# Output-gate panels beside the delta rule's blocks, gain and bias of the gate stages on ScalarE, forget gate and first scores placed earlier

**Profile.** One profiled execution on the slowest core, in us unless ns is written; L12 is line 12 of the kernel. 1 busy time (PEld: TensorE's weight loads), 2 busy tenths in 40 slices (PEclk: granted clock), 3 DMA queues, 4 the chain that ended last, 5 costly groups with the idle time before them and its releaser, 6 DMA issues.

```text
span 1500.7 us, 30947 instructions
## 1 busy us (share of the span) xinstructions
PE 1418.9 (95%) x11068; PEld 1364.9 (91%) x11068; DVE 1064.4 (71%) x1663; ACT 912.9 (61%) x1522; POOL 422.0 (28%) x432
## 2 busy tenths in 40 slices
PE   6989988999999999999999899999998989999997
PEld 6889978999999999999998789999998868999997
DVE  7776745888857978888479758665476665866557
ACT  5623244655685466556876767557765786555874
POOL 4122000642403416424036007321055021722004
PEclk9989998999999999999999999999998999999999
DMA  5422213456554564565654325555644613565662
GB/s 204 141 83 85 71 43 109 144 163 185 179 190 143 170 184 153 168 184 180 196 155 154 93 84 176 182 183 175 202 140 144 189 63 100 183 188 176 192 186 85
DMA packets 62725, 226.00 MB, mean 151 GB/s; under 512 B 6960, under 2 KB 8240, under 8 KB 62640
## 3 DMA queue, kind: packets, MB, share of 16 engines
q1 hardware_dynamic: 61776, 221.87, 47.4%
q10 hardware_dynamic: 864, 3.01, 0.6%
HBM read 223.80 MB, written 1.05 MB: 150 GB/s over the span
## 4 chain that ended last, share of the span: by engine, by line
PE 62%; DVE 21%; ACT 6%; issue 6%; POOL 3%; DMA 1%; DVEq 1%; SPq 0%; ACTq 0%
PE bank L404 16%; PE bank L405 16%; PE bank L406 16%; DVE w_lo L1641 8%; DVE cv L2002 2%; POOL h L2348 1%; ACT w_hi L1078 1%; DVE x_lo L1680 1%; DVE r L1739 1%; DVE tg L1704 1%; DVE tu L1704 1%; ACT unused L1065 1%; PE bank L447 1%; DVE r L1684 1%; POOL h L2346 1%
## 5 line engine op out<-in xcount | busy, mean ns | idle before, releaser
L404 PE MATMUL bank<-x_hi,w_hi 128*128 128x258 f32 (+5 forms) x2096 | 607.5, 290 | 25.5 <-DVE w_lo L1641 11.1
L406 PE MATMUL bank<-x_hi,w_lo 128*128 128x258 f32 (+5 forms) x2096 | 598.3, 285 | 0.0
L405 PE MATMUL bank<-x_lo,w_hi 128*128 128x258 f32 (+5 forms) x2096 | 598.0, 285 | 0.0
L404 PEld LDWEIGHTS bank<-x_hi,w_hi 128*128 128x128 f32 x2096 | 400.4, 191 | 34.3 <-issue 18.4
L1641 DVE TENSOR_TENSOR w_lo<-raw,w_hi 128x1024 fp32r<-128x1024 f32 x299 | 395.4, 1337 | 45.0 <-ACT w_hi L1078 30.7
L405 PEld LDWEIGHTS bank<-x_lo,w_hi 128*128 128x128 f32 x2096 | 401.1, 191 | 0.4
L406 PEld LDWEIGHTS bank<-x_hi,w_lo 128*128 128x128 f32 x2096 | 400.8, 191 | 0.0
L1078 ACT ACTIVATE w_hi<-raw 128x1024 fp32r<-128x1024 f32 x299 | 313.6, 1053 | 118.2 <-PE bank L406 101.9
L1639 DVE SCALAR_TENSOR_TENSOR w_lo<-raw,negmean,w_hi 128x1024 fp32r<-128x1024 f32 x120 | 155.5, 1298 | 146.3 <-ACT w_hi L1076 145.4
L404 PE MATMUL bank<-a_hi,w_hi 128*128 (+2 forms) x704 | 198.3, 282 | 5.3 <-DVE w_lo L1639 5.3
L406 PE MATMUL bank<-a_hi,w_lo 128*128 (+2 forms) x704 | 198.1, 281 | 0.0
(11 more groups left out here) (440 smaller groups left out, 2257.1 us busy)
## 6 DMA issues: line engine op xcount, KB each, us to landing
raw<-w SPq DMA_DIRECT2D x419, 512.0 KB, 3.7
h<-h SPq DMA_DIRECT2D x2, 544.0 KB, 6.7
out<-h SPq DMA_DIRECT2D x8, 128.0 KB, 1.9
T<-cs ACTq DMA_DIRECT2D x1, 960.0 KB, 4.5
con_b<-cb ACTq DMA_DIRECT2D x1, 712.0 KB, 4.2
smx<-pin ACTq DMA_DIRECT2D x1, 512.0 KB, 5.1
con_g<-ca ACTq DMA_DIRECT2D x1, 421.5 KB, 8.1
prm<-par ACTq DMA_DIRECT2D x1, 202.0 KB, 4.7
```

The source lines that it names most:

```text
L404: pe.matmul(o, wh, xh, start=first, stop=False)
L405: pe.matmul(o, wh, xl, start=False, stop=False)
L406: return pe.matmul(o, wl, xh, start=False, stop=last)
```

**Old kernel.**

| | before |
|---|---|
| median of 3 runs | 1502.22 us (1500.52 to 1502.37) |
| the profiled execution | 1502.62 us, span 1500.7 us |
| granted TensorE clock, mean | 0.978 |
| busy: TensorE / VectorE / ScalarE / GpSimd | 95% / 71% / 61% / 28% |
| chain that ended last | TensorE 62%, VectorE 21%, ScalarE 6%, issue 6%, GpSimd 3% |

**Computes.**

```python
# gated delta rule, 8 heads of 128
qkv = jax.nn.silu(causal_dwconv(qkv, conv_w))
beta = jax.nn.sigmoid(b_raw)
g = -jnp.exp(a_log) * jax.nn.softplus(a_raw + dt_bias)
o = chunk_gated_delta_rule(q, k, v, g, beta)     # a triangular solve in each chunk, then
                                                 # v_new = u - w @ state; o = q_g @ state + qk @ v_new
                                                 # state = state * exp(g_last) + k_dec^T @ v_new
o = o * lax.rsqrt(jnp.mean(o * o, -1) + RMS_EPS) * norm_w
o = (o * jax.nn.silu(z)) @ w_out

# forgetting attention, 16 heads of 64
dcum = lax.cumsum(jax.nn.log_sigmoid(f_logit + b_f), axis=1)
logits = q @ k^T * FOX_DIM ** -0.5 + dcum[t] - dcum[s]
o = softmax(causal(logits)) @ v

# end of each of the last two layers ("gate stage")
x = layer_norm_2(DEEPNORM_ALPHA * x + swiglu(x, ...), ln2_g, ln2_b)
x = x + jax.nn.sigmoid(x @ ple_w_gate + ple_b_gate) * (p @ ple_w_proj)
```

**Modification.**

- Delta rule: the z panels stand together, five beside the gram matrices and three within the substitution; the last four q panels and the eight v panels go into the three levels, four in each; none is left in the recurrence. The gates' matmuls come one panel later, and the sigmoid of beta is computed on ScalarE by exp and ln, without VectorE's add and reciprocal. Value transposes of the second four heads come behind `vn0`.
- Gate stages: GpSimd only multiplies by `rstd`; gain and bias move to ScalarE, and weight parts are taken ahead of the gating.
- Forgetting layer: the gate panel and the first q panel are multiplied tile by tile together; the gate's function is spread over the q and k panels; the scores of the first two heads come ahead of the second half of the values, their exponents under it.

```diff
-_SIZES = [("ba", 1), ("kq", 16), ("z0", 5), ("v", 8), ("z1", 3), ("a_out", 8), ("up0", 2 * FT), ("down0", FT), ("b_in", 24), ("b_out", 8),
+_SIZES = [("ba", 1), ("kq", 12), ("z", 8), ("qv", 12), ("a_out", 8), ("up0", 2 * FT), ("down0", FT), ("b_in", 24), ("b_out", 8),
...
+            def pair_by_tile(u0, N, x_set, x):
+
+                for k in range(KT):
+                    pe.wait_ge(S("x_ready"), X_LO_BEFORE[x_set] + k + 1)
+                    c = slice(k * P, k * P + P)
+                    for u in (u0, u0 + 1):
+                        if k == 0:
+                            start_unit(u, u)
+                        mm = three(acc[u % RING][:, 0:N], w_hi[:, u % RING, c], w_lo[:, u % RING, c], x[0][:, k, 0:N], x[1][:, k, 0:N], k == 0, k == KT - 1)
+                        if k == KT - 1:
+                            mm.then_inc(S("unit_done"), 1)
...
-            k0, q0, z0, v0, z1 = U["kq"], U["kq"] + 8, U["z0"], U["v"], U["z1"]
-            panels(k0, 4, L)
+            k0, q0, z0, qv = U["kq"], U["kq"] + 8, U["z"], U["qv"]
...
             pe.matmul(o[:, 384:512], C("ones", slice(64, 72)), wide_a[64:72, :], start=False, stop=True).then_inc(filled("gates"), 1)
-            panels(k0 + 4, 1, L)
+            panels(k0 + 5, 1, L)
             pe.wait_ge(S("g_parts"), 1)
             decay(1)
             decay(2)
             decay(3)
...
-                    panels(q0 + 3 + b, 1, L)
-
-            panels(z0, 1, L)
+                    panels(z0 + b - 1, 1, L)
+
+            panels(z0 + 4, 1, L)
             pe.wait_ge(S("own_set"), 1)
             pe.wait_ge(S("sub_in"), 16)
             for j in range(SUB - 1):
                 sub_rows(j)
-                if j in (3, 7, 11, 14):
-                    panels(z0 + 1 + j // 4, 1, L)
+                if j in (3, 7, 11):
+                    panels(z0 + 5 + j // 4, 1, L)
...
             for lv in LEVELS:
                 for g in range(3):
                     first_product(lv, g)
-                panels(v0 + 3 * lv - 12, 2 if lv == 6 else 3, L)
+                panels(qv + 4 * lv - 16, 4, L)
                 for g in range(3):
...
-            square_sums("ss_q", slice(0, L))
             turned("kt0", [packed[:, 0, :]])
             for i in range(2):
                 turned(f"kt{i + 1}", [kqv[:, hd, CHUNK[1]] for hd in heads_of(i)])
+            pe.wait_ge(S("q_squared"), 8)
+            square_sums("ss_q", slice(0, L))
             decayed_q(1)
             decayed_q(2)
             pe.wait_ge(S("kqv_silu"), 20)
             for c in range(2):
                 turned(f"vt{c + 1}", [kqv[:, 16 + hd, CHUNK[c + 1]] for hd in heads_of(0)])
+            pe.wait_ge(S("packed"), 2)
+            turned("vt0", [packed[:, 1, :]])
             decayed_q(3)
             decayed_q(4)
-            pe.wait_ge(S("kqv_silu"), 24)
-            for c in range(2):
-                turned(f"vt{c + 3}", [kqv[:, 16 + hd, CHUNK[c + 1]] for hd in heads_of(1)])
-            pe.wait_ge(S("packed"), 2)
-            turned("vt0", [packed[:, 1, :]])
-
             was_read(pe, "vt0")
             for g in range(3):
                 was_read(pe, f"ty6.{g}")
             o = take("vn0")
             pe.matmul(o[:, 0:P], Y[:, 0, :], v_beta[:, 0, :], start=True, stop=True).then_inc(filled("vn0"), 1)
+            for c in range(2):
+                turned(f"vt{c + 3}", [kqv[:, 16 + hd, CHUNK[c + 1]] for hd in heads_of(1)])
             pe.wait_ge(S("v_spread"), 1)
             was_read(pe, "kt2")
...
             k_times_state(1, state1)
-            panels(z1, 1, L)
             solved(1)
...
             k_times_state(2, state2)
-            panels(z1 + 1, 1, L)
             solved(2)
             now = q_times_state(2, state2)
-            panels(z1 + 2, 1, L)
             for i in range(2):
...
-            panels(U["f_f"], 1, SEQ, "ple", (yp_hi, yp_lo))
-            panels(U["f_qk"], 16, SEQ, None, (yp_hi, yp_lo))
-            for g in range(2):
-                pe.wait_ge(S("acc_used"), U["f_v"] + 2 * g - 2)
-                tokens(U["f_v"] + 4 * g, KT, yp_hi, yp_lo, v_banks(g))
-                if g == 0:
-                    mean_of_h(6, SEQ)
+            pair_by_tile(U["f_f"], SEQ, "ple", (yp_hi, yp_lo))
+            panels(U["f_qk"] + 1, 9, SEQ, None, (yp_hi, yp_lo))
+            mean_of_h(6, SEQ)
+            panels(U["f_qk"] + 10, 6, SEQ, None, (yp_hi, yp_lo))
+            pe.wait_ge(S("acc_used"), U["f_v"] - 2)
+            tokens(U["f_v"], KT, yp_hi, yp_lo, v_banks(0))
             pe.wait_ge(S("dn_ready"), 1)
             pe.wait_ge(S("sel_set"), 1)
+            pe.wait_ge(S("acc_used"), U["f_v"])
+            for hd in range(2):
+                scores_fox(hd).then_inc(S("sm_scores"), 1)
+            tokens(U["f_v"] + 4, KT, yp_hi, yp_lo, v_banks(1))
             pe.wait_ge(S("hm_set"), 7)
             o_base[0] = 8
             softmax_heads(16, 8, scores_fox, lambda i, hd: v_f[:, i, hd // 8, (hd % 8) * 64:(hd % 8) * 64 + 64])
...
-            A(gt[top, 0, :], ba[top, 0:L], ACT.Exp, scale=-1.0).then_inc(S("gate_act"), 1)
+            A(gt[0:64, 0, :], ba[0:64, 0:L], ACT.Copy).then_inc(S("gate_act"), 1)
             A(gt[low, 0, :], ba[low, 0:L], ACT.Abs, bias=one_of(0, "dt_bias")[low]).then_inc(S("gate_act"), 1)
             act.wait_ge(S("gate_act"), 2)
-            A(gt[low, 1, :], gt[low, 0, :], ACT.Exp, scale=-1.0).then_inc(S("gate_act"), 1)
+            A(gt[:, 1, :], gt[:, 0, :], ACT.Exp, scale=-1.0).then_inc(S("gate_act"), 1)
             act.wait_ge(S("gate_act"), 3)
-            A(gt[low, 1, :], gt[low, 1, :], ACT.Ln, bias=1.0).then_inc(S("gate_act"), 1)
+            A(gt[:, 1, :], gt[:, 1, :], ACT.Ln, bias=1.0).then_inc(S("gate_act"), 1)
             A(exp_a[low, :], one_of(0, "a_log")[low], ACT.Exp).then_inc(S("gate_act"), 1)
+            act.wait_ge(S("gate_act"), 5)
+            act.wait_ge(S("rows_zero"), 1)
+            A(rows_a[top, :], gt[top, 1, :], ACT.Exp, scale=-1.0).then_inc(S("gate_act"), 1)
             ahead(U["ba"], U["ba"])
...
+                def gain_and_bias(k):
+                    act.wait_ge(S("ln_h1"), KT * (4 + 2 * i) + k + 1)
+                    A(h[:, k, 0:SEQ], h[:, k, 0:SEQ], ACT.Identity, bias=par_col(f"ln_b{n}", k), scale=par_col(f"ln_g{n}", k)).then_inc(S("ln_h"), 1)
+
                 for m in range(KT):
                     u = gate + m
                     act.wait_ge(S("unit_done"), u + 1)
+                    if m < KT - 1:
+                        ahead(u, u)
                     if m >= 2:
                         act.wait_ge(S("ple_h"), KT * i + m - 1)
-                    ahead(u, u)
-                    if i == 0 and m >= 2:
-                        y_copy(m - 2)
+                        if i == 0:
+                            y_copy(m - 2)
                     act.wait_ge(S("gate_t"), KT * i + m + 1)
                     A(sl[:, m % 2, 0:SEQ], tu[:, m % 2, 0:SEQ], ACT.Sigmoid, bias=wbs[:, m % 2:m % 2 + 1]).then_inc(S("gate_s"), 1)
+                    if m == 0:
+                        gain_and_bias(0)
+                    if m < KT - 1:
+                        gain_and_bias(m + 1)
...
+                if j == 1:
+                    act.preload_act_table_set("natural_log_exp_and_others")
+                    act.wait_ge(S("acc_used"), U["f_f"] + 1)
+                    A(fl[0:16, 1, :], fl[0:16, 0, :], ACT.Abs).then_inc(S("f_act"), 1)
+                elif j == 2:
+                    act.wait_ge(S("f_act"), 1)
+                    A(fl[0:16, 1, :], fl[0:16, 1, :], ACT.Exp, scale=-1.0).then_inc(S("f_act"), 1)
+                elif j == 3:
+                    act.wait_ge(S("f_act"), 2)
+                    A(fl[0:16, 1, :], fl[0:16, 1, :], ACT.Ln, bias=1.0).then_inc(S("f_act"), 1)
+                elif j == 9:
                     act.wait_ge(S("dcum"), 1)
                     act.wait_ge(S("fox_zero"), 1)
                     A(dn[0:16, :], fl[0:16, 4, :], ACT.Copy).then_inc(S("dn_hi"), 1)
+                elif j == 10:
+                    mean_read(6, SEQ)
+            for g in range(2):
                 for j in range(4):
                     u = U["f_v"] + 4 * g + j
                     act.wait_ge(S("unit_done"), u + 1)
                     ahead(u, u)
+                    if g == 1 and j < 2:
+                        exponents(8 + j)
                 act.wait_ge(S("acc_used"), U["f_v"] + 4 * g)
                 for half in range(2):
                     A(v_f[:, half, g, :], v_banks(g)[half][:, :], ACT.Copy).then_inc(S("acc_used"), 2)
...
-            link(V.tensor_scalar(gt[top, 1, :], gt[top, 0, :], 1.0, None, ALU.add))
+            link(v)
             V.tensor_tensor(rows_r[96:128, 0, :], gt[64:96, 0, :], rows_r[64:96, 0, :].bitcast(F32), ALU.subtract).then_inc(S("g_parts"), 1)
             conv(1)
-            link(V.reciprocal(rows_a[top, :], gt[top, 1, :]))
+            dve.wait_ge(S("gate_act"), 6)
...
+            def next_z(i):
+                ahead(U["z"] + i, U["z"] + i)
+
             matrix(0)
```

(168 more changed lines are left out.)

25 lines of the change are left out of this document (4 added, 21 removed).

**Outcome.** New time over old: 0.9815, so faster.

| | before | after |
|---|---|---|
| median | 1501.37 us (1499.73 to 1502.37) | 1473.19 us (1472.74 to 1476.72) |
| ratio | | 0.9815, 95% interval 0.9803 to 0.9827 |
| span of the profiled execution | 1500.7 us | 1471.3 us |
| TensorE busy | 1418.9 us | 1405.8 us |
| granted TensorE clock, mean | 0.978 | 0.990 |

The change makes the kernel 28.2 us faster. TensorE has the same 11068 matmuls in both profiles, so the 29.4 us between the spans can be told apart: its idle time fell from 81.8 to 65.5 us (16.3 us), and its busy time by 13.1 us, because more of the same work ran at the higher clock.

What follows compares the result with a forecast made beforehand. TensorE, busy 95% of the span, sets the time, so gains come only from its idle or lower-clock stretches. Sum: 2.5 + 7 + 5 + 6.5 = 21, so 1481 us; the range allows half given back, or the clock recovering too.

Steps and rivals of the forecast that it cites:

- Delta rule: Delta rule: waits before the substitution (5.4 us) and at the gates (3.8 us) mostly go, 8 us together; net 5 to 7.
- Recurrence without its panels: Recurrence in the delta rule: losing three filler panels exposes latency they covered, estimated 3 us, part at a lower clock.
- Substitution: Delta rule, ahead of the substitution: most of a 5.4 us wait goes, four VectorE convolutions becoming weight splits alone.
- First gate stage: After the first gate stage: about 7 of 9 us return, from a 5.1 us wait and 3.9 us lost clock.
- the shared wait: After the first gate stage: two panels share the wait for low parts tile by tile, reason for the 7 us.
- Forgetting layer: Ahead of the last attention: first scores and exponents under the values' second half return 5 of 6.6 us.
- Last gate stage: Last gate stage: with GpSimd's second step on ScalarE, it ends with its last panel, about 2.5 us sooner.
- The rival: Bare recurrence, some 35 us, at half clock and ScalarE stalling TensorE: costs about 25 us, 1506 us; chance of slower 0.03.

**Why the prediction held, and which terms of it were mis-sized.**

The time came out 28.2 us lower (ratio 0.9815, 0.9803 to 0.9827); 21 us had been forecast (1481 us), in a range that allowed half of it to be given back or the clock to recover as well. The direction and the places were right, and the main cause is the one forecast: TensorE stood still or ran at the lower clock in four stages (the delta rule, both gate stages, the forgetting layer), and the change fills or shortens most of these waits. The profile shows it as 16.3 us less idle time and 13.1 us less busy time for the same 11068 matmuls. Three kernels with one part each gained 12.3, 9.8 and 7.4 us, 29.5 us together. But the terms were sized unevenly, and the recovered clock, left out of the sum in the delta rule, is most of what the forecast lacked.

- **Delta rule: forecast 5 to 7 us, 12.7 us in the trace, 12.3 us alone.** This step failed. For the gates and the substitution only the waits were priced (3.8 and 5.4 us), not the clock behind them, though for the other stages that was done. In the kernel before, the 10.9 us behind the wait at the gates ran at 0.69 of the clock, 8.2 us behind the next at 0.66, 9.0 us behind the third at 0.80. With these waits filled by useless matmuls and kept as long as they were, the kernel took 1494.7 instead of 1501.9 us, 5.3 us less by the ratio (0.9965, 0.9952 to 0.9977), with a clock of 1.00 in these places, so that price is shown. Of the 12.7 us, 7.2 are clock and 5.5 idle time. The sum had a slip too: 8 us of waits less 3 us of latency are 5, and 6.5 was added.
- **Recurrence without its panels: forecast 3 us of uncovered latency, about 1 us found.** This term was too large. With three panels put back there, the changed kernel took 1478.6 us; the recurrence, from its first matmul to the first output panel, grew by 7.5 us for 1.0 us less idling. Against the kernel before, the stretch shrank from 45.4 to 36.5 us and TensorE's idle time in it grew from 7.1 to 7.9 us, with eight transposes (1.0 us) moved into it. Each step handles the heads in two halves: VectorE works on the first half while TensorE multiplies the second; that this is why so little was bare is argued, not run.
- **Substitution.** The wait ahead of it went, as forecast. Not forecast: the wait behind it grew from 2.6 to 5.4 us. It has one panel less beside it (three instead of four); that this is the cause was not run.
- **First gate stage: forecast 7 us, 5.8 us found.** GpSimd needed 11.5 us for gain and bias and 6.9 us for the multiplication of eight tiles. With gain and bias on ScalarE and two panels multiplied tile by tile, the wait for the next layer's input fell from 5.1 to 1.0 us, and the clock there is 1.00 instead of 0.53. The step that missed is the shared wait: the pair of panels now waits 2.4 us for the second panel's low part. To the first value matmul the whole change gains 5.8 us, this part alone 6.2 us.
- **Forgetting layer: forecast 5 us, 7.2 us found.** From the first value matmul to the output panels 64.8 us became 57.6 us, 4.8 us of it idle time and 2.4 us clock. The forecast had read 4.8 us of idle time and 1.8 us of lost clock there and counted on 5 of these 6.6 us. Alone, the part gains 5.7 us there and 7.4 us in the kernel's time.
- **Last gate stage: forecast 2.5 us, 3.0 us found.** The chain now ends with the last panel's gating. The forecast read GpSimd's 0.88 and 1.73 us per tile from the middle of the stage; over its eight tiles the means are 0.84 and 1.16 us.

The rival, the recurrence at half clock and ScalarE stalling TensorE, did not come about: from the first matmul of the recurrence to the first output panel the mean clock is 0.90 (0.85 before), with 1.00 in the steps of its two chunks, and the waits inside them are 0.3 to 0.4 us each. ScalarE is busy 62% of the span (61% before), and none of TensorE's waits among the key panels ends with it.

Open: how much of the delta rule's gain belongs to the z panels beside the blocks alone, which were not run by themselves. With only the gates' matmuls a panel later and beta's sigmoid on ScalarE the kernel gained 5.1 us (3.3 to 7.0). In the traces the substitution starts at 102.0 us in the kernel before, at 97.0 us with the gates alone and at 89.6 us in the changed kernel: about 12 of the 12.7 us are gained by then, and what follows, the bare recurrence included, adds little. Open too is which of its steps shortened the first gate stage: GpSimd's lighter work, the earlier weight parts or the pairing of the panels.

**What to carry to other kernels.**

Price a wait of TensorE with the stretch behind it: read the granted clock there, and add what the work lost. Spend filler work where the profile shows a wait, and take it out of steps whose two halves already cover each other; idle time of the stretch, with and without, tells which is which. Where an engine off the matmul path runs two operations per tile and is the slower one, moving one of them to an engine with room can take the lag away: here the last stage ended 3.0 us sooner.

**What the runs showed of the hardware that was not expected.**

- Useless matmuls can pay: 78 of them in three waits made the kernel before 5.3 us faster (3.5 to 7.2).
- Even behind a wait of 2.1 us, in the kernel before, the clock was low: 0.66 over the next 8.2 us.
- How long the clock stays low is not the same from one execution to the next. Behind the same wait of 5.4 us after the substitution, with the same instructions, the changed kernel and the kernel with the delta rule's part alone show:

```profile
108.35:114.00 5.65, 5.65 (x29) 5.65 (x29) 0.00 (x0) 2.56 (x5) 0.00 (x0) 0.53 0.00 0
114.00:120.00 6.00, 6.00 (x53) 6.00 (x51) 2.74 (x3) 0.18 (x1) 0.00 (x0) 1.00 0.01 3
```

```profile
109.00:121.00 12.00, 10.70 (x51) 10.70 (x51) 3.16 (x4) 2.56 (x5) 0.00 (x0) 0.51 0.02 6
121.00:126.00 5.00, 5.00 (x23) 5.00 (x23) 0.82 (x1) 0.00 (x0) 0.00 (x0) 0.50 0.02 3
126.00:131.00 5.00, 5.00 (x40) 5.00 (x40) 3.39 (x6) 3.10 (x5) 1.34 (x1) 0.96 0.00 0
```

The first is back at full clock after 6 us, the second after about 16 us. The delta rule's part alone was measured at 1487.95, 1488.22, 1494.00 and 1494.66 us, the profiled execution among the slower two; the two lengths of the low stretch would account for most of these 6 us, but why one or the other occurs stays open.
